# A decoder layer on eight cores: the order of its mixer rewritten, the taps of a convolution gathered on VectorE, and the weight ring widened by one slot

**Profile.** How to read it: one execution, slowest core, us unless ns; L and a number is a source line. 1 busy time by engine, 2 the same in 40 slices (tenths; PEclk the granted TensorE clock), 3 DMA queues, 4 the chain that set the end, 5 groups by cost and what they waited for, 6 DMA issues and landing times.

```text
span 1244.2 us, 10935 instructions; the slowest of 8 cores (1220.3 to 1244.2 us)
## 1 busy us (share of the span) xinstructions
PE 1003.7 (81%) x4456; PEld 459.2 (37%) x4456; DVE 523.1 (42%) x802; ACT 214.1 (17%) x285; POOL 218.1 (18%) x179
## 2 busy tenths in 40 slices
PE   4899999986639999987888999974699878666665
PEld 2344544443316556532322545362244332111111
DVE  2324433379896755450101100049999873000001
ACT  3124333330223343520000100010000000000000
POOL 0000000049960000000000001022233332333310
PEclk8999999997758889999888888986555556999999
DMA  9999999784368999999999999989999999999996
GB/s 305 315 311 300 290 286 281 232 288 143 115 190 274 280 289 322 340 343 337 341 341 336 343 338 341 339 230 327 340 337 338 334 337 339 337 335 339 342 333 232
DMA packets 56146, 377.02 MB, mean 303 GB/s; under 512 B 6536, under 2 KB 9224, under 8 KB 11296
## 3 DMA queue, kind: packets, MB, share of 16 engines
q1 hardware_dynamic: 34176, 237.24, 58.7%
q0 software_dynamic: 18432, 134.23, 31.8%
q10 hardware_dynamic: 3488, 4.85, 1.4%
HBM read 374.72 MB, written 0.52 MB: 302 GB/s over the span
## 4 chain that ended last, share of the span: by engine, by line
PE 43%; DMA 35%; DVE 13%; issue 7%; ACT 1%; SPq 1%; ACTq 0%; POOL 0%; DVEq 0%; POOLq 0%
DMA ring<-d_peer_v,expert_rows 15%; PE psum L450 13%; DMA ring<-d_peer_u,expert_rows 5%; PE psum L461 5%; DMA ring<-d_mix 4%; PE psum L493 4%; PE psum L495 4%; PE psum L494 4%; DMA ring<-d_k 3%; PE psum L681 3%; PE psum L465 3%; DMA ring<-d_q 2%; DMA ring<-d_cg 2%; DVE work L1441 2%; PE psum L667 1%
## 5 line engine op out<-in xcount | busy, mean ns | idle before, releaser
L802 PE MATMUL psum<-ring,act_spread 128*64 128x512 f32 x512 | 124.2, 610 | 66.8 <-DMA ring<-d_peer_v,expert_rows 66.8
L785 PE MATMUL psum<-x_rows,pick_row 128*128 128x512 f32 x256 | 142.1, 688 | 22.3 <-DVE work L1441 22.2
L1441 DVE SCALAR_TENSOR_TENSOR work<-ring,psum 128x1024 f32<-128x1024 f32 x128 | 148.0, 1217 | 13.9 <-DMA ring<-d_peer_u,expert_rows 12.5
L493 PE MATMUL psum<-x_hi,w_hi 128*128 128x512 f32 x256 | 109.1, 426 | 20.3 <-issue 13.0
L450 PE MATMUL psum<-ring,work 128*64 128x512 f32 x384 | 94.9, 638 | 19.7 <-DMA ring<-d_mix 12.0
L495 PE MATMUL psum<-x_hi,w_lo 128*128 128x512 f32 x256 | 105.3, 411 | 0.0
L494 PE MATMUL psum<-x_lo,w_hi 128*128 128x512 f32 x256 | 105.1, 411 | 0.0
L1280 DVE SCALAR_TENSOR_TENSOR residual<-residual,psum 128x1024 f32<-128x1024 f32 x3 | 3.7, 1221 | 235.5 <-PE psum L802 196.2
L785 PEld LDWEIGHTS psum<-x_rows,pick_row 128*128 128x128 f32 x256 | 62.8, 303 | 100.5 <-DVE work L1441 98.9
L1039 DVE TENSOR_TENSOR w_lo<-ring,w_hi 128x1024 fp32r<-128x1024 f32 x32 | 40.6, 1273 | 136.4 <-ACT w_hi L815 136.3
L450 PE MATMUL psum<-ring,x_window 128*64 128x512 f32 x384 | 94.4, 644 | 0.0
(11 more groups left out here) (226 smaller groups left out, 1086.0 us busy)
## 6 DMA issues: line engine op xcount, KB each, us to landing
ring<-d_cg SPq DMA_DIRECT2D x16, 1024.0 KB, 11.1
ring<-d_xr SPq DMA_DIRECT2D x16, 1024.0 KB, 12.0
ring<-d_gr SPq DMA_DIRECT2D x16, 1024.0 KB, 10.5
ring<-d_ca SPq DMA_DIRECT2D x16, 1024.0 KB, 10.8
ring<-d_grnn SPq DMA_DIRECT2D x16, 1024.0 KB, 8.8
ring<-d_gconf SPq DMA_DIRECT2D x16, 1024.0 KB, 9.3
ring<-d_rnn SPq DMA_DIRECT2D x16, 1024.0 KB, 12.4
ring<-d_cfo SPq DMA_DIRECT2D x16, 1024.0 KB, 13.8
```

The costliest lines, as they stand in the source:

```text
L493: pe.matmul(xr_bank(c), wh, xh, start=kk == 0, stop=False)
L785: ins = pe.matmul(psum[:, 2 + 2 * (i % 3) + b, :], pick[:, t * QUAD:(t + PARTS) * QUAD], x_rows[:, k * HALF + b * BANK:k * HALF + (b + 1) ...
L802: ins = pe.matmul(psum[k * OWN:(k + 1) * OWN, b, :], spread[:, n * OWN:(n + 1) * OWN], all_ring[g % SLOTS_ALL][:, k * HALF + b * BANK:k * ...
L1441: dve.scalar_tensor_tensor(junk[k][:, :], all_ring[t % SLOTS_ALL][:, k * HALF:(k + 1) * HALF], 1.0, pair(1 + i % 3), ALU.mult, ALU.mult, a ...
```

**Timings so far.**

| | us |
|---|---|
| median of 3 runs | 1256.16 (1255.15 to 1283.8) |
| profiled execution, time | 1245.96 |
| its span on core 1, the slowest | 1244.2 |
| spans of the cores | 1220.3 to 1244.2 |
| PE busy | 1003.7 |
| DVE busy | 523.1 |
| ACT busy | 214.1 |
| POOL busy | 218.1 |

**Task.**

```python
proj = x @ w_in + b_in                       # 2048 -> 6 x 2048
xr, gr, ca, cg, g_rnn, g_conf = split(proj)
xr = causal_dwconv(xr, 4 taps)
h = rg_lru(xr, w_a, w_x, ...)                # 16 blocks of 128 features, a scan over all tokens
y_rnn = (h * gelu(gr)) @ w_rnn_out
c = causal_dwconv(ca * sigmoid(cg), 31 taps)
c = silu(layer_norm(c))
y_conf = c @ w_conf_out + b_conf_out
merged = sigmoid(g_rnn) * y_rnn + sigmoid(g_conf) * y_conf
mix = merged @ w_mix_out
```

**Change tried.**

- **Order of a step.** Step c is now: both halves of `xr(c)`, then half of the step's other tiles, then the gate products of the same block c, then the other tiles. `lru_second(c)` moves into step c on ACT and DVE. `xr` keeps bank 0 throughout.
- **Table of tiles.** `SLOTS` now has 3, 7, 8, 9, 8, 9, 9, 9, 9, 9, 6, 4, 5, 5, 5 and 4 tiles. The first half of the features of `cg` and `ca` comes first (steps 0 to 2), the second in steps 3 to 5, and squares join from step 2 on. Three `rnn` tiles remain behind the last step.
- **Taps.** POOL's taps are gone. DVE makes all 31, by halves of the features: 62 taps of 128 x 512 elements (`TAPS`, `tap(h, k)`), 9, 13, 9, 7, 8, 9 and 7 of them in steps 3 to 9. The last three of a step stand inside `lru_second`. `join` is gone.
- **Start.** The first loads are one quarter of x, the `xr` tile of block 0, and the other quarters; `xr(0)` waits for x quarter by quarter. The two window tiles ahead of it are gone, and so is the load of `x96` (768 KB): POOL copies it from the tiles of x.
- **Window products.** Those for the own 64 tokens are two matmuls of 32 weight columns instead of one of 64.
- **Banks.** `grnn` and `rnn` use banks 4 and 5, which the window leaves free; `gr`, `gconf` and `cfo` banks 6 and 7. `rnn` products wait for `grnn` instead of `gconf`.
- **Ring.** 7 slots in the mixer; the other 6 come into use when the last half of `xr` is done. The gate weights come in 8 loads of 256 KB instead of 16 of 128 KB.

```diff
-RING, MORE = 6, 7
+RING, MORE = 7, 6
...
-POOL_TAPS = 18
-TAP_SLOTS = {7: range(0, 4), 8: range(4, 7), 9: range(7, 10), 10: range(10, CONF_K - POOL_TAPS)}
+TAPS = [(h, k) for h in range(2) for k in range(CONF_K)]
+TAP_SLOTS = dict(zip(range(3, 10), (9, 13, 9, 7, 8, 9, 7)))
...
+    names = ("cg0", "ca0"), ("cg1", "ca1"), ("gr", "grnn", "gconf", "rnn", "cfo")
+    window0, window1, squares = ([(n, k) for n in part for k in range(KC if part is names[2] else HK)] for part in names)
+    gr, grnn, gconf, rnn, cfo = (squares[i * KC:(i + 1) * KC] for i in range(5))
+    slots = [window0[:3], window0[3:10], window0[10:] + gr[:2], gr[2:5] + window1[:6], window1[6:12] + gr[5:7],
+             window1[12:] + gr[7:12], gr[12:] + grnn[:5], grnn[5:14], grnn[14:] + gconf[:7], gconf[7:],
+             rnn[:6], rnn[6:10], rnn[10:11] + cfo[:4], rnn[11:12] + cfo[4:8], rnn[12:13] + cfo[8:12], cfo[12:]]
+    return slots, rnn[13:]
...
+                    if old is None:
+                        if place[t] >= RING:
+                            sp.wait_ge(xr_half, 2 * KC)
...
+                    if t == ("xw", 3):
                         sp.dma_start(vec[:, :], dram["vecs"]).then_inc(vec_in, 16)
                         sp.dma_start(mask[:, :], dram["mask"].to_broadcast([P, SEQ])).then_inc(mask_in, 16)
+                        sp.dma_start(gw[:, :], dram["gates_w"][0]).then_inc(gw_in, 16)
...
-                            pe.matmul(win_own[t[0][:2]][b * OWN:(b + 1) * OWN, :], xown(k),
-                                      tile(t)[:, r * HALF + b * BANK:r * HALF + (b + 1) * BANK],
-                                      start=k == 0, stop=k == KC - 1)
+                            for g in range(OWN // HALO):
+                                to, own = b * OWN + g * HALO, x96[:, k * WIN + (1 + g) * HALO:k * WIN + (2 + g) * HALO]
+                                pe.matmul(win_own[t[0][:2]][to:to + HALO, :], own,
+                                          tile(t)[:, r * HALF + b * BANK:r * HALF + (b + 1) * BANK],
+                                          start=k == 0, stop=k == KC - 1, tile_position=(0, to))
...
                 for c in range(KC):
                     xr(c, 0)
-                    if c:
-                        lru_gates(c - 1)
+                    xr(c, 1)
...
                     for i, t in enumerate(SLOTS[c]):
...
+                        if i == (len(SLOTS[c]) + 1) // 2:
+                            lru_gates(c)
...
-                            xr(c, 1)
...
+                        elif n == "grnn":
+                            pe.wait_ge(A.sem, A.at("cwin1_1"))
+                            square_tile(2, xown(k), t, k == 0, k == KC - 1)
...
+                def tap(h, k):
+
+                    src = win[:, :, k + 2:k + 2 + OWN].rearrange("p (j h) t -> p j h t", h=2)[:, :, h, :]
+                    acc, product = by_half(r1[0][:, :], h), by_half((r1[1] if k else r1[0])[:, :], h)
+                    own(dve.tensor_tensor(product, src, weights_of("conf_w", h, k), ALU.mult), f"tap{h}_{k}")
+                    own(dve.tensor_tensor(acc, acc, product if k else weights_of("conf_b", h), ALU.add),
+                        f"conv_add{h}_{k}")
...
```

More of the change, by code:

```diff
@@ L104, in mixer_order @@
 def mixer_order():
[L105 to L123, removed]
+    names = ("cg0", "ca0"), ("cg1", "ca1"), ("gr", "grnn", "gconf", "rnn", "cfo")
[5 more added lines that the diff above has]
+    return slots, rnn[13:]
+SLOTS, REST = mixer_order()
 HEAD_ORDER = (0, 2, 1, 3)
@@ L136, in load_order @@
             order.append(t)
-            if i == len(tiles) // 2 and c + 1 < KC:
+            if i == 1 and c + 1 < KC:
                 order.append(("xr", c + 1))
@@ L194, in program @@
         cstat = sb("conf_stats", [P, 4 * OWN], ctx=actx)
+        x96 = sb("x_window", [P, KC * WIN], ctx=actx)
+        w_hi = [sb(f"w_hi{i}", [P, HALF], F32R, actx) for i in range(2)]
+        w_lo = [sb(f"w_lo{i}", [P, HALF], F32R, actx) for i in range(2)]
+        x_hi = sb("x_hi", [P, KC * SEQ], F32R, actx)
+        x_lo = sb("x_lo", [P, KC * SEQ], F32R, actx)
         actx.close()
         bctx = ExitStack()
-        mem = sb("mem", [P, 2 * D], ctx=bctx)
         mem_t = sb("mem_t", [P, KC * M], ctx=bctx)
@@ L203, in program @@
         p_t = sb("probs_t", [P, 2 * M], ctx=bctx)
-        sb("room", [P, 3 * BANK], ctx=bctx)
-        extra = [sb(f"ring{RING + i}", [P, D], ctx=bctx) for i in range(MORE)]
+        sb("room", [P, ROOM], ctx=bctx)
         ln_rows = sb("norm_rows", [2 * NLN, HALF], ctx=bctx)
         row_pick = sb("norm_row_pick", [2 * NLN, NLN * P], ctx=bctx)
+        mem = sb("mem", [P, 2 * D], ctx=bctx)
+        ring += [sb(f"ring{RING + i}", [P, D], ctx=bctx) for i in range(MORE)]
         bctx.close()
@@ L271, in program @@
         tile_used = count("tile_used")
+        loaded = [sem(f"ring_loaded{i}") for i in range(SLOTS_ALL)]
+        vec_in, const_in, mask_in, ln_in, out_sent = (
+            sem(n) for n in ("vec_in", "const_in", "mask_in", "norm_rows_in", "out_sent"))
+        gw_in = sem("gates_in")
+        x96_made = sem("x_window_made")
         xr_half = sem("lru_input_half")
@@ L288, in program @@
         for t in order_a + order_b:
-            if t in EARLY:
-                turn.insert(0, EARLY[t])
-            if t == ALL_FREE:
-                turn = [i for i in range(RING, SLOTS_ALL) if i not in turn] + turn
-            place[t] = turn.pop(0)
-            turn.append(place[t])
-        for t in order_a + order_b:
-            s = place[t]
-            before[t] = last.get(s)
-            nth[t] = nth[last[s]] + 1 if s in last else 1
-            last[s] = t
-        all_ring = ring + extra
+            if t == MORE_FROM:
+                turn = list(range(RING, SLOTS_ALL)) + turn
+            i = turn.pop(0)
+            turn.append(i)
+            place[t], before[t] = i, last.get(i)
+            nth[t] = nth[last[i]] + 1 if i in last else 1
+            last[i] = t
         def tile(t):
-            return all_ring[place[t]]
+            return ring[place[t]]
         def in_ring(eng, t):
@@ L1110, in lru_second @@
                        .then_inc(V.sem, V.mark(f"ix{c}"))
-                    if tap is not None:
-                        tap_product(tap)
+                    for t in taps[:1]:
+                        tap(*t)
                     dve.wait_ge(A.sem, A.at(f"a2{c}"))
@@ L1116, in lru_second @@
                        .then_inc(V.sem, V.mark(f"m2{c}"))
-                    if tap is not None:
-                        tap_sum(tap)
+                    for t in taps[1:]:
+                        tap(*t)
                     dve.wait_ge(A.sem, A.at(f"root{c}"))
@@ L1235, in _ @@
+                    if c == 11:
                         dve.wait_ge(A.sem, A.at("conf_sd"))
```

377 lines of the change are left out of this document (167 added, 210 removed).

**After the run.** Change in run time: -3.3%.

The changed kernel takes 1193.03 us, the median of ten runs (1189.89 to 1213.32), against 1255.66 for the kernel before in ten runs beside them (1232.32 to 1294.65). The ratio is 0.9665, with a 95% interval of 0.9636 to 0.9693: faster by 3.3%. The profiled execution took 1194.08 us and core 2, the slowest, had a span of 1192.3.

A forecast was written before the change was run, and what follows sets the result against it. The old mixer was held by a POOL-caused stall, then a load-bound tail. PE work 436, start 16, waits 4 + 4 + 5 + 5, clock 16 gave `merged` at 486; plus 690 less 7: 1169 span, 1180 us median, range 1150 to 1205.

The forecast's parts named there:

- The bound of before: Old mixer loses most in one stall in 281:365: POOL's work slows DVE's rows, and PE waits for DVE.
- Units and taps: Mixer unit costs: a window tile 2.7 us on PE, a tap two DVE rows of 0.73 us, 1.46 in all.
- The rivals of DVE and of window products one after the other: DVE bounds, tap rows 1.24 us: 1233 us, chance 0.08; window positions not overlapping: 1355 us, chance 0.05.
- two terms of 5: Mixer: 5 us (0 to 10) for PE waiting on DVE, 5 us (0 to 12) for loads and PE waiting on each other.
- The rival of 284 GB/s: Loads bound the mixer at 284 GB/s: `merged` at about 517 us, median 1219 us, chance 0.10.
- above 290 GB/s throughout: Sign that the forecast is right: loads stay above 290 GB/s throughout the mixer.
- The start: Start of the mixer: `xr(0)` ends at about 27 us, 16 later than its own 11.3 us of work.
- The clock: Mixer on the slowest core: a low-clock stretch could cost 33 us; half, 16, was taken, putting `merged` at 486 us.
- `merged` 60 to 90 us earlier on each core: Sign that the forecast is right: the mixer's result `merged` comes 60 to 90 us earlier on each core.
- the rival of the clock: Clock stays low, 0.81 for all the mixer's 420 us behind the start: 1262 us, no change, chance 0.06.
- The gain in the tail: After `merged`: earlier `mem` load with six slots free saves 7 us (0 to 12) of 690; sign, 683 to 690 us.
- the wait that I named: Old mixer, 240:400: PE's gate product waits for DVE's `xc_lo`, 31.6 us at once.

The follow-up runs named there:

- rows of 64, even table and later row loads: Changed kernel with squares spread evenly over steps 6 to 15, twelve row loads issued in step 1, own-token window products in 64-column rows: median 1175.93, ratio 0.9503.
- the few taps: Changed kernel with four of DVE's 62 taps, the other 58 left out: median 1215.89 us in four runs, too scattered for a ratio.
- six slots: Changed kernel with six ring slots in the mixer and seven further ones behind it: lowest run 1183.79 us against 1164.78.
- 64 columns: Changed kernel with own-token window products in two 64-column rows as before: median 1202.28, ratio 0.9558; also run with even squares and row loads in step 1: 1175.93.
- slots at `merged`: Changed kernel with the six further slots coming into use when `merged` is made, not at the last `xr`: median 1206.27 us, ratio 0.9708.
- one pair of kernels: Changed kernel with squares spread evenly and row loads in step 1: median 1187.51 with 32-column window rows, 1175.93 with 64-column rows.
- the other: Changed kernel itself with 32-column window rows, median 1193.93 in its repetition, against the same with 64-column rows, median 1202.28.

**Why the prediction came out as it did.**

The step lengths of core 0, at clock 1.00 nearly throughout, against the working:

| | predicted | core 0 |
|---|---|---|
| `xr(1)` starts | 36.5 (27 + 1.4 + 3 x 2.7) | 44.9 |
| steps 1 to 5 | 164.2 | 162.5 |
| steps 6 to 10 | 140.5 + 10 | 151.2 |
| steps 11 to 14 | 84.5 + 2 | 87.6 |
| `xr(15)` to `merged` | 31.1 | 32.0 |
| `merged` | 470 | 478.2 |

- **The bound of before** held: the stall was POOL's, and its removal is worth 52 us of `merged`, nearly all of the 56 (538.0 to 481.7) that full-clock cores gain. I never priced it by itself. Had I done so, I would have seen how little is left for the rest of the change in the mixer: 4 us, and room on DVE for the 17 taps that this measurement leaves out. The window rows alone are worth 17 us and the seventh slot 11, so by the sum (an estimate) the rest of the rewrite costs some 24 of these 28. It fits that with rows of 64, even table and later row loads, `merged` is at 483.9, beside 485.5 in the kernel before without POOL's taps.
- **Units and taps** held: a window tile 2.6 instead of 2.7, tap rows at 0.72, DVE no bound. The rivals of DVE and of window products one after the other are out.
- **Loads** held at 10 us in the middle steps (two terms of 5): 10.7 measured. But the cause was loads alone, and none of it DVE, as the few taps show. The rival of 284 GB/s is out: 337 to 342 where the queue was full. My sign "above 290 GB/s throughout" was the wrong one: on cores at 0.82 the rate was 258, as PE set the pace.
- **The start failed.** `xr(0)` ends at 28.4, near my 27, but I let the next step follow at once. Twelve issues moved from SP to ACT's queue, late window tiles and the clock behind the waits add 8 us: on core 0 a wait of 4.6 us and then 0.50 of the clock in 37:43. Moving the issues by a step gives 5.2 back in `merged`. My list of the change doesn't name this move, and the working has no term for it.
- **The clock failed in size.** I took half of a low stretch, 16 us. The slowest of eight cores has a whole one: steps 1 to 6 take 218.8 us on core 2 and 192.7 on core 0, 26.1 more; with 4.6 more in step 0 and 2.7 in steps 7 to 10 its `merged` is at 511.2 instead of my 486. A mean over cores is the wrong term in a time that is a maximum. My sign "`merged` 60 to 90 us earlier on each core" failed mainly for this: 75.4, 69.3 and 60.0 on cores 0, 1 and 7, but 21.3 to 51.5 on the others. The two largest are of cores that had the low clock in the kernel before, and core 6, at full clock in both, gains only 51.5. That no core stays low all along is what the rival of the clock had wrong. The Trainium skill (TensorE: Matmul & The Clock Gate, Part 1) puts the fall to 13/16 at the third core of a die that runs dense matmuls, for all of the die. The level agrees (0.81 to 0.82). The rest doesn't: in 60:225 all eight cores had PE busy nearly without a gap at 0.98 to 1.00 (six slots, or 64 columns), or one pair alone was low (slots at `merged`).
- **The gain in the tail was undersized:** 10 to 11 us instead of 7, all of it from the six slots. So my sign of 683 to 690 us failed too: it is 675 to 681.
- **The time:** span 1192.3 instead of 1169; 25 of it `merged`, less 2 in the tail. The 0.8% from execution to median wasn't there (1194.08 and 1193.03), which took 9 back by luck, and 1180 against 1193.03 is left. The time lies in the range, and the wait that I named is the cause; the terms of start and clock were both too small.

**What to carry to other kernels.**

When a profile shows one stall, price its removal alone before summing up all else: here leaving out POOL's taps, which is a measurement and no kernel, was worth as much as the rewrite. Where the time is that of the slowest core, ask what the slowest meets (a whole low-clock stretch), not the mean, and try the form that is slower on paper too: rows that cost each core 17 us came out ahead in one pair of kernels, and not in the other. And count the DMA issues that a change moves onto a computing engine's queue, by the 0.6 us that each takes there.

**What the runs showed of the hardware.**

- POOL's fp32 tensor_tensor rows of 128 x 1024 and DVE's rows with both inputs in SBUF run in turns: 2.30 us for a DVE row of 0.69, and 1.70 for a copy of 128 x 64 that takes 0.19 alone. A row with a PSUM input stays at 0.74.
- The low clock (0.81 to 0.82) came in stretches of some 160 us, to both cores of a pair at a time, in steps 1 to 6 to none to three of the four pairs. In steps 1 to 6 it cost core 2 26 us.
- Behind a wait of 3.9 us PE had 0.50 of its clock (core 1, 43:48), and a window tile of 2.7 us took 5.3; on core 0 the same followed a wait of 4.6 us.
- With PE busy without a gap and at 1.00 (core 0, 60:225) the DMA engines still gave 311 GB/s; full queues gave 337 to 342.
